# Convolution's mean and variance products placed earlier in the mixer's end, and two low parts placed in the inverse and the scan

**Trace summary.** The page is one execution under the profiler, slowest core; times in us unless marked ns, Lnnn a source line. Parts: engine busy times, 40 slices in busy tenths (PEclk is TensorE's granted clock), DMA queues, the critical chain, the costliest instruction groups (busy, mean ns, idle before and its releaser), DMA issues.

```text
span 1358.2 us, 21429 instructions
## 1 busy us (share of the span) xinstructions
PE 1317.6 (97%) x6926; PEld 1095.6 (81%) x6926; DVE 1063.9 (78%) x1281; ACT 974.1 (72%) x1377; POOL 91.9 (7%) x73
## 2 busy tenths in 40 slices
PE   7999999999999999999999999999999999999998
PEld 6998678888798977788888888778887788887886
DVE  5775765555477657898999988898988899988996
ACT  6678574444466886688877887787887788787784
POOL 0145100000001740000000000000000000000000
PEclk9999999999999999899999999999999999999999
DMA  9412265555252115599999999899999899998995
GB/s 331 139 63 79 80 216 187 187 186 184 85 184 91 63 48 170 204 357 336 338 366 381 337 356 349 294 368 369 336 356 336 305 378 353 352 356 320 360 372 196
DMA packets 97134, 351.92 MB, mean 259 GB/s; under 512 B 10928, under 2 KB 11712, under 8 KB 96896
## 3 DMA queue, kind: packets, MB, share of 16 engines
q1 hardware_dynamic: 96080, 348.23, 71.1%
q0 software_dynamic: 368, 1.57, 0.3%
q10 hardware_dynamic: 576, 0.70, 0.2%
HBM read 348.62 MB, written 1.84 MB: 258 GB/s over the span
## 4 chain that ended last, share of the span: by engine, by line
PE 85%; DVE 6%; ACT 3%; issue 3%; DMA 2%; POOL 0%; DVEq 0%; ACTq 0%; SPq 0%; POOLq 0%
PE bank L969 72%; DVE wlo L412 3%; PE bank L1322 2%; PE bank L1128 1%; PE bank L1387 1%; PE bank L1116 1%; DMA arena<-in_wst 1%; PE bank L1139 1%; ACT whi L407 1%; DMA raw<-in_wst 1%; PE bank L1408 1%; PE bank L1083 1%; PE bank L1397 0%; DMA vec<-in_vecs 0%; PE bank L1482 0%
## 5 line engine op out<-in xcount | busy, mean ns | idle before, releaser
L412 DVE TENSOR_TENSOR wlo<-raw,whi 128x1024 fp32r<-128x1024 f32 x460 | 556.4, 1231 | 76.9 <-ACT whi L407 72.6
L407 ACT ACTIVATE whi<-raw 128x1024 fp32r<-128x1024 f32 x460 | 482.2, 1056 | 113.7 <-PE bank L969 59.9
L969 PE MATMUL bank<-whi,xhi 128*128 128x512 f32 (+2 forms) x1016 | 403.8, 397 | 6.7 <-DVE wlo L412 5.3
L969 PE MATMUL bank<-whi,xlo 128*128 128x512 f32 (+2 forms) x1016 | 391.7, 386 | 0.0
L969 PE MATMUL bank<-wlo,xhi 128*128 128x512 f32 (+2 forms) x1016 | 389.8, 384 | 0.0
L412 DVE TENSOR_TENSOR wlo<-arena,whi 128x1024 fp32r<-128x1024 f32 x198 | 241.3, 1222 | 57.0 <-ACT whi L407 54.0
L407 ACT ACTIVATE whi<-arena 128x1024 fp32r<-128x1024 f32 x198 | 209.2, 1061 | 56.7 <-PE bank L969 44.1
L969 PEld LDWEIGHTS bank<-whi,xhi 128*128 128x128 f32 x1016 | 191.2, 188 | 44.3 <-issue 10.2
L969 PEld LDWEIGHTS bank<-whi,xlo 128*128 128x128 f32 x1016 | 191.1, 188 | 39.4
L969 PEld LDWEIGHTS bank<-wlo,xhi 128*128 128x128 f32 x1016 | 191.7, 189 | 36.7 <-issue 2.2
L969 PE MATMUL bank<-whi,hthi 128*128 128x512 f32 x432 | 171.9, 398 | 1.7 <-DVE htlo L1799 1.6
(11 more groups left out here) (288 smaller groups left out, 1235.8 us busy)
## 6 DMA issues: line engine op xcount, KB each, us to landing
raw<-in_wst SPq DMA_DIRECT2D x458, 512.0 KB, 5.3
arena<-in_wst SPq DMA_DIRECT2D x198, 512.0 KB, 5.2
con<-in_cons SPq DMA_DIRECT2D x1, 1414.0 KB, 11.0
h<-in_x SPq DMA_DIRECT2D x2, 512.0 KB, 4.5
lor<-in_lora SPq DMA_DIRECT2D x1, 768.0 KB, 12.4
ext_dram<-arena POOLq DMA_DIRECT2D x1, 768.0 KB, 7.4
bias<-ext_dram POOLq DMA_DIRECT2D x1, 512.0 KB, 5.8
out_h<-h SPq DMA_DIRECT2D x2, 256.0 KB, 2.6
```

What stands on the lines that cost most here:

```text
L407: e.activation(whi[:, n % HELD, used(n)], landing(n)[:, used(n)], ACT.Copy).then_inc(sem("w_high"), 1)
L412: e.tensor_tensor(wlo[:, n % HELD, used(n)], landing(n)[:, used(n)], whi[:, n % HELD, used(n)].bitcast(F32), ALU.subtract).then_inc(sem("w ...
L969: ins = mm(out_, a, b, start=start and n == 0, stop=stop_ and n == 2, skip_group_check=True)
```

**Timings so far.**

| what | value |
|---|---|
| median of three runs | 1356.29 us |
| profiled execution, its own time | 1359.96 us |
| its span | 1358.2 us |
| PE busy | 1317.6 us, 97% |
| DVE busy | 1063.9 us, 78% |
| ACT busy | 974.1 us, 72% |
| chain that ended last | PE 85%, DVE 6%, ACT 3% |
| share of the chain at line 969 (the split products) | 72% |
| end of the mixers, layer 0 / layer 1 | about 134 to 180 us / 493 to 539 us |

**Computes.**

```python
# B: GLU -> causal depthwise conv (width 31) -> LayerNorm over groups of 64 channels -> silu
h = u * sigmoid(gate)
h = depthwise_conv(h, conv_w) + conv_b
h = layer_norm(h, over=64_channels, eps=1e-5) * ln_g + ln_b
yb = silu(h)
# all mixers
y = concatenate([ya, yb, yc, yd])          # A attention, B conv, C RWKV-7, D gated linear attention
h = h + y @ w_out
```

**Change tried.** The mean product of B moves from behind the attention output to between the transposes of the first and the second query tile, and the variance product from there to just ahead of the attention output. ScalarE takes the high part of A's output after B's logarithm, exponential and table load. VectorE subtracts B's mean and squares directly after the low part of C's output. The low part of unit 26 moves to the last inverse level, that of unit 27 into the scan behind `transfer(2)`, and the low parts of units 28 to 31 ahead of A's. Some semaphores are merged (`B_ln` into `B_rs`, `D_e` into `D_ln`, `R_dif` into `R_mk`, `ext_mm` and `ext_sb` into `ext`), and the two small tables of the attention bias are counted on `con2_in`, which is then waited for at 96. The diff, without the other lines that only rename a semaphore:

```diff
@@ -474,8 +476,8 @@
             sp.dma_start(g2s[:], gla2).then_inc(sem("con2_in"), 16)
             sp.dma_start(rou[:], router).then_inc(sem("con2_in"), 16)
             o, n = CON["buckets"]
-            sp.dma_start(bkt, cons[:, o:o + n]).then_inc(sem("ext_in"), 16)
-            sp.dma_start(rel, relb).then_inc(sem("ext_in"), 16)
+            sp.dma_start(bkt, cons[:, o:o + n]).then_inc(sem("con2_in"), 16)
+            sp.dma_start(rel, relb).then_inc(sem("con2_in"), 16)
 
             def load(n, depth, source):
                 sp.wait_ge(sem("w_split"), n + 1 - depth)
@@ -773,13 +775,13 @@
                     act(mats[:, 0:4, n, :], four(b), ACT.Copy).then_inc(sem("A_pt"), 1)
                 hi(e, unit(L, 30))
                 hi(e, unit(L, 31))
-                y_high(L, 2, "A_pv")
 
                 e.wait_ge(sem("B_var"), L + 1)
-                act(sqB, two(2), ACT.Ln, bias=C("eps", 2, 3)).then_inc(sem("B_ln"), 1)
-                e.wait_ge(sem("B_ln"), L + 1)
+                act(sqB, two(2), ACT.Ln, bias=C("eps", 2, 3)).then_inc(sem("B_rs"), 1)
+                e.wait_ge(sem("B_rs"), 2 * L + 1)
                 act(sqB, sqB, ACT.Exp, scale=-0.5).then_inc(sem("B_rs"), 1)
                 tables(SET_SILU)
+                y_high(L, 2, "A_pv")
                 e.wait_ge(sem("B_norm"), L + 1)
                 for i in range(PAIRS):
                     ins = act(yT[:, 2 + i, :], acc[:, i, :], ACT.Silu, scale=V(L, "conv_g", i),
@@ -1273,10 +1275,15 @@
                 project(L, 0)
                 e.wait_ge(sem("A_p"), T * L + 1)
                 turn_p(0, 0)
+                e.wait_ge(sem("B_add"), (CW + 1) * (L + 1))
+                e.wait_ge(sem("C_ln"), L + 1)
+                mm(bank[2][:, :], blk, acc, start=True, stop=True).then_inc(sem("B_mean"), 1)
                 e.wait_ge(sem("A_p"), T * (L + 1))
                 turn_p(1, 6)
                 turn_p(2, 7)
                 project(L, 1)
+                e.wait_ge(sem("B_xc"), L + 1)
+                mm(bank[2][:, :], blk, sqB, start=True, stop=True).then_inc(sem("B_var"), 1)
                 e.wait_ge(sem("A_pt"), 3 * (L + 1))
                 for i in range(PAIRS):
                     for m in range(2):
@@ -1287,22 +1294,17 @@
                         mm(o[:, P:S], vv[0], pt(4 + 2 * hh), start=False, stop=False, skip_group_check=True)
                         ins = mm(o[:, P:S], vv[1], pt(5 + 2 * hh), start=False, stop=True, skip_group_check=True)
                 ins.then_inc(sem("A_pv"), 1)
-                e.wait_ge(sem("B_add"), (CW + 1) * (L + 1))
-                e.wait_ge(sem("C_ln"), L + 1)
-                mm(bank[2][:, :], blk, acc, start=True, stop=True).then_inc(sem("B_mean"), 1)
-                e.wait_ge(sem("B_xc"), L + 1)
-                mm(bank[2][:, :], blk, sqB, start=True, stop=True).then_inc(sem("B_var"), 1)
                 project(L, 2)
                 project(L, 3)
 
             def bias():
 
-                e.wait_ge(sem("ext_in"), 32)
+                e.wait_ge(sem("con2_in"), 96)
                 for hh in range(4):
                     rows = slice(32 * hh, 32 * hh + 32)
                     ins = mm(bank[2 + hh][:, 0:3 * P], rel[rows, :], bkt[rows, :], start=True, stop=True,
                              tile_position=(32 * hh, 0))
-                ins.then_inc(sem("ext_mm"), 1)
+                ins.then_inc(sem("ext"), 1)
 
             e.wait_ge(sem("con_in"), 32)
 
@@ -1694,7 +1696,7 @@
                                 ch(tt(cm, con_D(c), C("bd_d"), ALU.mult))
                                 stt(SD[:, c, :], SD[:, c - 1, :], eb[:, c * CHUNK + CHUNK - 1:(c + 1) * CHUNK], cm,
                                     ALU.mult, ALU.add).then_inc(sem("D_st"), 1)
-                    a, b = ((19, 19), (19, 20), (20, 21), (21, 23), (23, 24), (24, 26))[l]
+                    a, b = ((19, 19), (19, 20), (20, 21), (21, 23), (23, 24), (24, 27))[l]
                     los(L, a, b)
 
                 for n in range(2):
@@ -1722,6 +1724,7 @@
                 e.wait_ge(sem("C_g0"), L + 1)
                 next_state(0)
                 transfer(2)
+                los(L, 27, 28)
                 e.wait_ge(sem("D_rs"), L + 1)
                 ch(stt(oD, oD, V(L, "gn_g"), rsD, ALU.mult, ALU.mult))
                 e.wait_ge(sem("D_silu"), L + 1)
@@ -1774,14 +1777,13 @@
                 shares(0)
                 shares(1)
                 y_low(L, 1, "y_C")
-                los(L, 26, 28)
-                los(L, 28, 30)
-                y_low(L, 2, "A_pv")
                 e.wait_ge(sem("B_mean"), L + 1)
                 ch(tt(acc, acc, two(2), ALU.subtract))
                 tt(sqB, acc, acc, ALU.mult).then_inc(sem("B_xc"), 1)
+                los(L, 28, 30)
                 los(L, 30, 32)
-                e.wait_ge(sem("B_rs"), L + 1)
+                y_low(L, 2, "A_pv")
+                e.wait_ge(sem("B_rs"), 2 * L + 2)
                 tt(acc, acc, sqB, ALU.mult).then_inc(sem("B_norm"), 1)
                 y_low(L, 3, "y_B")
                 los(L, LAYER_UNITS, LAYER_UNITS + AHEAD)
@@ -659,8 +661,8 @@
                 weigh(2)
 
                 e.wait_ge(sem("D_abs"), L + 1)
-                act(els, els, ACT.Exp).then_inc(sem("D_e"), 1)
-                e.wait_ge(sem("D_e"), L + 1)
+                act(els, els, ACT.Exp).then_inc(sem("D_ln"), 1)
+                e.wait_ge(sem("D_ln"), 2 * L + 1)
                 act(els, els, ACT.Ln, bias=1.0).then_inc(sem("D_ln"), 1)
                 z_evac(L, 16)
 
```

More of the change, by code:

```diff
@@ L92 @@
 NEG = -1e30
+EXT_COPIED = 5
 SET_SIGMOID, SET_SQRT, SET_LN_EXP, SET_SILU = 2, 3, 6, 18
@@ L585, in bias @@
             def bias():
-                e.wait_ge(sem("ext_mm"), 1)
+                e.wait_ge(sem("ext"), 1)
                 for hh in range(4):
-                    act(ext[:, hh, :], bank[2 + hh][:, 0:3 * P], ACT.Copy).then_inc(sem("ext_sb"), 1)
+                    act(ext[:, hh, :], bank[2 + hh][:, 0:3 * P], ACT.Copy).then_inc(sem("ext"), 1)
             def mixers(L):
@@ L935, in _ @@
                 hi(e, MOE_AT + n)
-            e.wait_ge(sem("R_dif"), 1)
+            e.wait_ge(sem("R_mk"), 2)
             act(dif, dif, ACT.Exp).then_inc(sem("R_exp"), 1)
@@ L1047, in mixers @@
                 if L == 0:
-                    e.wait_ge(sem("con2_in"), 64)
+                    e.wait_ge(sem("con2_in"), 96)
                 e.wait_ge(sem("C_lin"), 3 * (L + 1))
@@ L1514, in conv @@
                     e.tensor_tensor(acc, taps[j % 2], acc if j > 0 else bias_, ALU.add).then_inc(sem("B_add"), 1)
-            e.wait_ge(sem("ext_sb"), 4)
+            e.wait_ge(sem("ext"), EXT_COPIED)
             e.dma_start(ext_dram, ext).then_inc(sem("ext_out"), 16)
@@ L1660, in mixers @@
                     if l == 0:
-                        e.wait_ge(sem("D_ln"), L + 1)
+                        e.wait_ge(sem("D_ln"), 2 * L + 2)
                         ch(stt(lsg, cumd, 0.0, els, ALU.min, ALU.subtract))
@@ L1941, in route @@
                 tt(mk, e1, e2, ALU.add).then_inc(sem("R_mk"), 1)
-                tt(dif, top[:, :, 1:2], top[:, :, 0:1], ALU.subtract).then_inc(sem("R_dif"), 1)
+                tt(dif, top[:, :, 1:2], top[:, :, 0:1], ALU.subtract).then_inc(sem("R_mk"), 1)
                 e.wait_ge(sem("R_exp"), 1)
```

**Forecast.** TensorE was taken to bound the mixer's end; gains of 1.1 and 0.55 us ahead of the third projection against 0.6 to 0.9 us lost per layer's scan summed near zero: 1355.7 us, range 1353.6 to 1358.0 us.

**After the run.** Change in run time: +0.57%.

| | before | changed |
|---|---|---|
| median | 1356.84 us (5 runs, 1354.78 to 1358.13) | 1364.57 us (5 runs, 1362.24 to 1366.09) |
| ratio | 1 | 1.0057, 95% interval 1.0044 to 1.0069 |
| profiled execution: span, mean granted clock | 1358.2 us, 0.992 | 1362.2 us, 0.985 |

The change makes the kernel 7.7 us slower. The two profiled executions differ by 4.0 us only, since single executions scatter. At the first product of the expert part, behind layer 1's mixers, the execution of after was 7.4 us late (557.38 against 549.95 us); from there to the end, where the order of no instruction is changed, it took 804.8 us against 808.2 us.

A forecast was written before the change was run, and what follows sets the result against it.

The forecast's parts named there:

- The gap ahead of the third projection: Between second and third output projections: the wait shrinks to about 5.05 us, saving 1.1 us in layer 0, 0.55 in layer 1.
- a third projection at full clock: Layer 0's third output projection: up to 1 us more gained if at full clock (11.94 against 10.97 us).
- The place between the transposes: The 0.74 us wait for unit 26's low part goes, but B's mean product adds about 0.86 us there; nothing gained.
- Unit 26's low part: Moved to the last inverse level, it was to fall into idle time of VectorE.
- The price of unit 27's low part: In VectorE's nearly critical scan: a further 1.15 us should push the scan's end by 0.6 to 0.9 us in each layer.
- path to the slower side: Low part in the scan costs full 1.2 us, TensorE's clock falls after the new gap, both layers: some 3 us, 1359.2 us.

**Why the prediction was wrong.**

The prediction was 1355.7 us, no change; measured were 1364.57 us against 1356.84, slower by 0.57%. The main cause is the low part of weight unit 27 that the change puts into VectorE's scan, ahead of two operations that GpSimd's convolution adds then block: with the clock at 1.00 the scan takes 7.91 us instead of 5.76, 2.15 us more in each layer, TensorE stands idle for 2.0 us, and in most layers its clock falls behind that idle time. With that one line put back behind the low part of C's output, the kernel took 1358.83 us; with the two low parts alone moved in the kernel before, 1362.35 us.

- **The gap ahead of the third projection.** The prediction shortened it to 5.05 us, from 6.22 us in layer 0 and 5.6 us in layer 1. That held: it measured 4.94 us in both layers. But by itself it brings nothing that can be measured: with the convolution's products and the order on ScalarE alone changed, the kernel took 1357.32 us against 1357.74. The prediction also hoped for up to 1 us more from a third projection at full clock. In the twelve layers traced with the products moved, the third and fourth projections took 11.17 to 11.22 us in eight and 12.74 to 12.80 us in four; in the four layers traced with the old order they took 11.94, 10.97, 10.99 and 11.01 us. So that gain did not come.
- **The place between the transposes.** The prediction gained nothing there, as the mean product takes the place of the wait for unit 26's low part. That held: between the first and the second projection of layer 0 lie 158.01 - 155.84 = 2.17 us after the change, about 2.2 us before.
- **Unit 26's low part.** The prediction put it into idle time of VectorE. That held: behind it VectorE was still idle for 6.2 us in layer 0, and with it there and unit 27's behind C's output, the ratio was 1.0009 (0.9994 to 1.0024).
- **The price of unit 27's low part was the term mis-sized.** The prediction said that 1.15 us more would push the scan's end by 0.6 to 0.9 us a layer. It measured 2.15 us. Two things were wrong with the term. Nothing took up a part of the low part, which delayed the operation behind it by 1.14 us. And the prediction knew from the 1.65 us of the product of the D output that a GpSimd add blocks such an operation, but did not ask which one would meet the add after the shift: the operation next to the low part, 0.74 us long before, now began while GpSimd added, took 1.77 us and so delayed the rest by another 1.02 us; the product of the D output took 1.64 us again, behind the next add. With GpSimd's last four adds cut to 4 columns the two took 0.74 and 0.69 us, the scan 5.92 us, and the kernel 1358.60 us. The Trainium skill, "SBUF — State Buffer", section "Who interferes with whom", says that a VectorE instruction with two SBUF inputs contends with a GpSimd instruction that reads SBUF, that the pair of ports the two share is an exclusive lock, and that issue order decides who blocks. The traces agree: the blocked operations end about 0.55 us behind GpSimd's add.
- **The step that failed outright was leaving the clock behind the scan's wait out of the sum.** The sum weighed the clock only in the third projection; only the path to the slower side had a falling clock, "after the new gap", and of its some 3 us in all, twice 1.2 us for the low part leave 0.6 us for the clock in both layers together. The 2.0 us of idle time that the change opens in the scan lowered the granted clock to between 0.79 and 0.82 over the scan's 12 to 16 us in five of the six layers traced with that gap, and it was 1.00 in each of the ten layers traced without it. With two useless products put into the gap, and VectorE just as late, the kernel took 1359.89 us against 1365.69 for the change beside it. So of the 9.2 us that the change cost in that comparison, 5.8 us by the medians (about half by the ratios) hang on TensorE's idle time and its clock, and the rest on the later output. The traces say the same: from the products ahead of the scan to the first output projection it is 10.44 us without the low part, 12.59 us with it and the clock at 1.00, and 14.8 to 15.0 us where the clock fell.
- **The path to the slower side was named too small.** It priced the low part at its full 1.2 us in both layers with a fallen clock behind the gap, 3 us in all. Both parts happened, each larger than that: 2.15 us a layer for the later output, and 2.2 to 2.4 us in each layer with the fallen clock.

What stays open: why the third and fourth projections take 11.17 us and not 10.97 with the products moved, even at full clock; what lowers the clock at the start of layer 1, where it stood between 0.66 and 1.00 over the eight traces whatever the place of the low parts; and why the same gap lowered the clock in five layers and not in the sixth.

**What to carry to other kernels.**

Before an operation is put ahead of others on VectorE, ask what GpSimd does at the shifted times: operations on two SBUF operands that overlapped nothing can come to stand behind an add of 1.3 us, so 1.2 us of moved work became 2.15 us. And when TensorE is the engine that bounds the time, as here with 97% busy, price a new wait of it twice: by its length, and by the slower clock behind it, which the busy share does not show but the granted clock by stretches does. Slack has to be read at the place itself: VectorE was idle for 6.2 us in the inverse, where unit 26's low part cost nothing, and had next to none in the scan, where TensorE waits for its results.

**What the runs showed of the hardware that was not expected.**

The granted clock fell behind only 2.0 us of idle time of TensorE, in five of six layers, and then stayed low for 6 to 7 us of small products: in layer 1 of the changed kernel the stretch from C's output to the first projection took 6.35 us against 4.53 us in layer 0, where it had not fallen, and the pair of products at line 1271 took 2.07 us against 1.13 us in the timelines. The Trainium skill, "TensorE: Matmul & The Clock Gate", section "What's actually happening", says that the clock depends on how busy TensorE has recently been, that the lower level is 1.2 GHz and the higher 2.4, and that the moment of a transition shifts from run to run. The first two agree with the traces: in the 1 us stretches from 509 to 514 us of the changed kernel the granted clock is 0.50, which is the lower level. On the last, the traces show that the same kernel can differ from run to run: 1.00 and 0.82 in the scan of layer 0 in its two traces; they show a fall that comes or stays away, and not its moment.

VectorE's blocking shows on scalar_tensor_tensor (0.74 us alone, 1.77 us behind an add) as well as on tensor_tensor (0.69 and 1.64 us), and the other way round GpSimd's add grew from 1.3 to 2.15 us when it came behind VectorE's low part.
